# A 31-tap convolution by two token phases, its stream through DRAM, and the pool map folded into a weight

### Which function is being tuned?

```python
h = jnp.einsum("btd,de->bte", x, w_in)                 # 1024 -> 4608
a_bg, a_cg, a_v, a_z, b_v, b_g, b_z, c_u, c_z = jnp.split(h, splits, axis=-1)   # 512 each
y_a = a_bg * causal_depthwise_conv(a_cg * a_v, conv_a_w, conv_a_b)   # 3 taps
y_a = y_a * jax.nn.silu(a_z)
u_b = b_v * jax.nn.sigmoid(b_g)                        # the gated stream
u_b = causal_depthwise_conv(u_b, conv_b_w, conv_b_b)   # 31 taps, 512 channels
u_b = jax.nn.silu(layer_norm(u_b, ln_b_g, ln_b_b))
y_b = u_b * jax.nn.silu(b_z)
p = multiscale_causal_pool(c_u)      # trailing mean over 2, 4, 8, 16 tokens, minus the token
p = jnp.einsum("btgc,gcd->btgd", p, pool_w) + pool_b   # 128 x 128 for each of 4 groups
y_c = p.reshape(bsz, t, W_C) * pool_scale
y_c = y_c * jax.nn.silu(c_z)
out = jnp.einsum("bte,ed->btd", jnp.concatenate([y_a, y_b, y_c], axis=-1), w_out)
return layer_norm(DEEPNORM_ALPHA * x + out, ln_g, ln_b)
```

### What was edited?

The convolution takes two token phases at once. A weight's 128 rows are 16 channels by 2 phases (even, odd tokens) by 4 shifts of two tokens; its 32 columns are 16 channels by 2 phases. A matmul over n/2 token pairs then serves eight tap positions and both phases, and four in a row make the 31 taps; a group of 128 channels is done in two halves (`r`) of 64.

The gated stream is written by phase to a DRAM tensor (`ustream`) when a tile's gate is done, and when all tiles of a channel group are there, four DMAs for each half read it from DRAM with its shifts. There are three stream buffers, each a half. The convolution leaves PSUM into `cbt`, and DMAs copy it from there to the rows of `cb`, by phase within each tile.

The pool map is multiplied into the pool input's weight by eight matmuls of 128 columns for each group in the first unit of a layer (`fold`); ScalarE writes the product over the weight in its ring slot, and a DMA stores it in DRAM for the layer's second unit, which loads it from there. The matmul behind the scan and the ScalarE copy behind it are gone, and the scale moves into the copy out of the projection, the bias into the last product.

```diff
+PIECES = ([(0, 1), (2,)], [(0, 1)], [(0, 1, 2)], [(0, 1)])
...
-    def conv(u, g, t):
-        n = UNIT_TILES[u][t][1]
-        it = P.add("cv", (u, g, t), 8 * (n + 50), hold=int(1.7 * US))
...
+    def conv(u, g, r):
+        h = 2 * (4 * u + g) + r
+
+        def go():
+            due = P.col
+            if h >= 3:
+                due = P.cv_end[h - 3] + int(12.0 * US) if h - 3 in P.cv_end else P.col + US
+            if h and h - 1 not in P.cv_end:
+                due = max(due, P.col + US)
+            if due > P.col:
+                P.wait_for(due, go)
+                return
+            for p, tl in enumerate(PIECES[u]):
+                n = sum(UNIT_TILES[u][t][1] for t in tl) // 2
+                it = P.add("cv", (u, g, r, p), 4 * (n + 40), hold=int(1.4 * US))
...
+        return go
...
+        if t == len(UNIT_TILES[u]) - 1:
+            for r in range(2):
+                P.u_free = max(b.end + int(4.2 * US), P.u_free) + int(3.0 * US)
+                P.wait_for(P.u_free + int(10.0 * US), conv(u, g, r))
+
+    def fold(u, i):
+        for h in range(2):
+            P.add("fo", (u, i, h), 4 * 150, hold=int(1.5 * US))
 
     def A_step(u, g, t):
...
+        if u % 2 == 0 and g == 3:
+            fold(u, t)
 
     def C_step(u, i, t):
-        it = group("Cu", u, i, t, int(1.8 * US))
+        group("Cu", u, i, t, int(1.8 * US))
         group("Cz", u, i, t, int(1.6 * US))
-        n = UNIT_TILES[u][t][1]
-        P.wait_for(it.end + int(7 * US), lambda: P.add("pp", (u, i, t), n + 6, hold=int(1.7 * US)))
+        if u % 2 == 0 and (i, t) == (1, 0):
+            fold(u, 3)
...
+    ud_d = nc.dram_tensor("ustream", [NL, 4, 128, 2, TOK // 2], BF16, kind="Internal").ap()
+    wf_d = nc.dram_tensor("wfold", [NL, 4, 128, 1024], BF16, kind="Internal").ap()
...
+        ub = sb("ub", [128, 3, 512], BF16)
+        cbt = sb("cbt", [128, 3, 512], BF16)
...
+        U = [bank_u[:, 1080 * i:1080 * i + 1080].bitcast(BF16) for i in range(3)]
...
             def conv(it):
+                u, g, r, p = it.key
+                q, h = 4 * u + g, u_half(u, g, r)
                 po = bank(it)
                 pe.wait_ge(sem["diag"], q + 1)
-                pe.wait_ge(d_u[uslot[it.key]], d_u_at[it.key])
-                for j in range(8):
+                pe.wait_ge(d_u[h % 3], 64 * (h // 3 + 1))
+                w = pairs(u) + 12
+                uv = U[h % 3][:, 0:4 * w].rearrange("p (s c) -> p s c", s=4)
+                tl = PIECES[u][p]
+                n = sum(UNIT_TILES[u][t][1] for t in tl) // 2
+                b = (UNIT_TILES[u][tl[0]][0] - UNIT_TILES[u][0][0]) // 2
+                for j in range(4):
                     for s4 in range(4):
-                        o = mm(po[32 * s4:32 * s4 + 32, 0:n], lhsT=Lm[:, q % 2, s4, j, :], rhs=uv[:, s4, d + 4 * j:d + 4 * j + n],
-                               start=(j == 0), stop=(j == 7), tile_position=(0, 32 * s4))
+                        o = mm(po[32 * s4:32 * s4 + 32, 0:n], lhsT=Lm[:, q % 2, 4 * r + s4, j, :], rhs=uv[:, s4, b + 4 * j:b + 4 * j + n],
+                               start=(j == 0), stop=(j == 3), tile_position=(0, 32 * s4))
                 o.then_inc(sem["cv"], 1)
...
-            def pool_product(it):
...
-                mm(po[:, 0:n], lhsT=pw[:, u // 2, CG[i], :], rhs=dpl[c % 2][:, 0:n], start=True, stop=True).then_inc(sem["pp"], 1)
+                pe.wait_ge(d_w[k % NSLOT], 16 * (k // NSLOT + 1))
+                for j in range(4):
+                    o = mm(po[:, 128 * j:128 * j + 128], lhsT=wrg[:, k % NSLOT, 4 * h + j, :], rhs=pw[:, u // 2, CG[i], :], start=True, stop=True)
+                o.then_inc(sem["fo"], 1)
...
+                    u, g, r, p = k
+                    m = num["cv", k]
+                    n = sum(UNIT_TILES[u][t][1] for t in PIECES[u][p]) // 2
                     act.wait_ge(sem["d_par"] if u < 2 else sem["d_parb"], 16)
-                    act.wait_ge(sem["cv"], num["cv", k])
-                    run(cb[:, g, off:off + n], ps[P.at["cv", k].bank][:, 0:n], AF.Identity, "cbe", scale=0.5, bias=pcol(u // 2, g, 4))
+                    if m > 3:
+                        act.wait_ge(d_cb[m % 3], d_cb_at[m - 3])
+                    act.wait_ge(sem["cv"], m)
+                    run(cbt[:, m % 3, 0:n], ps[P.at["cv", k].bank][:, 0:n], AF.Identity, "cbe", scale=0.5, bias=pcol(u // 2, g, 4 + 5 * r))
...
-                    run(uac[:, i % 2, c:c + n], ps[P.at["Cu", k].bank][:, 0:n], AF.Copy, "cua", scale=(0.5 if POOL_W[CG[i]] == 2 else 1.0))
+                    run(uac[:, i % 2, c:c + n], ps[P.at["Cu", k].bank][:, 0:n], AF.Identity, "cua", scale=psc[:, u // 2, CG[i]:CG[i] + 1])
...
-                elif stage == "qpp":
-                    u, i, t = k
-                    n = UNIT_TILES[u][t][1]
-                    m = num["Cu", k]
-                    act.wait_ge(sem["yC"], m - 2)
-                    act.wait_ge(sem["kb"], 2)
-                    act.wait_ge(sem["pp"], m)
-                    run(qp[m % 2][:, 0:n], ps[P.at["pp", k].bank][:, 0:n], AF.Identity, "qpp", scale=pcol(u // 2, CG[i], 8), bias=bsc[:, u // 2, CG[i]:CG[i] + 1])
+                elif stage == "fld":
+                    u, i, h = k
+                    act.wait_ge(sem["fo"], num["fo", k])
+                    run(wrg[:, wfirst[u, 28 + 2 * i] % NSLOT, 4 * h:4 * h + 4, :].rearrange("p k c -> p (k c)"), ps[P.at["fo", k].bank][:], AF.Copy, "fld")
...
+                    n, m = reach(u, t, 32)[1], num["Bg", k]
+                    if m > 3:
+                        dve.wait_ge(d_us[m % 3], 16 * ((m - 1) // 3))
                     dve.wait_ge(sem["gate"], m)
-                    stt_(ub[:, g % 2, c:c + n], sgc[:, m % 2, 0:n], 1.0, ps[P.at["Bv", k].bank][:, 0:n], ALU.add, ALU.mult, "glu")
...
+                    stt_(yb[:, 8 + CG[i], off:off + n], qp[m % 2][:, 0:n], bsc[:, u // 2, CG[i]:CG[i] + 1], sC[m % 3][:, 0:n], ALU.add, ALU.mult, "yC")
...
+            src = w_in_d[u // 2, ci]
+            if u % 2 and ci >= 28 and ci % 2 == 0:
+                i = (ci - 28) // 2
+                pool.wait_ge(d_wf[i], 16 * (u // 2 + 1))
+                src = wf_d[u // 2, i]
+            pool.h.dma_start(out=wrg[:, k % NSLOT].rearrange("p k c -> p (k c)"), in_=src).then_inc(d_w[k % NSLOT], 16)
...
+            for u in range(4):
+                for g in range(4):
+                    for r in range(2):
+                        h = u_half(u, g, r)
+                        at = end("Bg", last(u, g)) + us(3.6 + 0.1 * r)
+                        if h >= 3:
+                            at = max(at, P.cv_end[h - 3] + us(0.9))
+                        stages.append((at, 0, "ud", (u, g, r)))
             for k in tiles["Bg"]:
-                stages.append((end("Bg", k) + us(1.5), 0, "ud", k))
+                stages.append((end("Bg", k) + us(1.4), 0, "us", k))
+            for k in tiles["cv"]:
+                stages.append((end("cv", k) + us(0.7), 0, "cbd", k))
+            for it in P.items:
+                if it.kind == "fo" and it.key[2]:
+                    stages.append((it.end + us(0.9), 0, "wf", it.key[0:2]))
...
+                    u, g, r = k
+                    h = u_half(u, g, r)
+                    w = pairs(u) + 12
+                    b0 = (UNIT_TILES[u][0][0] - 30) // 2
+                    if h >= 3:
+                        sp.wait_ge(sem["cv"], cv_last[h - 3])
+                    if u > 0 and 2 * g + r < 3:
+                        sp.wait_ge(sem["yC"], total["C", u - 1])
+                    m = num["Bg", last(u, g)]
+                    for x in range(max(1, m - 2), m + 1):
+                        sp.wait_ge(d_us[x % 3], 16 * ((x + 2) // 3))
+                    for s4 in range(4):
+                        c = 64 * r + 16 * s4
+                        src = ud_d[u // 2, g, c:c + 16, 0, b0:b0 + w]
+                        src = bass.AP(src.tensor, src.offset, [[TOK // 2, 32], [1, 4], [1, w]])
+                        d.dma_start(out=U[h % 3][:, s4 * w:s4 * w + w], in_=src).then_inc(d_u[h % 3], 16)
+                elif stage == "us":
                     u, g, t = k
                     tok, n, _ = reach(u, t, 32)
...
-                    uv = (U1 if u % 2 else U0)[i][:, 0:4 * w].rearrange("p (s c) -> p s c", s=4)
-                    for s4 in range(4):
-                        src = ub[32 * s4:32 * s4 + 32, g % 2, src_c:src_c + w]
-                        src = bass.AP(src.tensor, src.offset, [src.ap[0], [1, 4], [1, w]])
-                        d.dma_start(out=uv[:, s4, :], in_=src).then_inc(d_u[i], 16)
+                    m = num["Bg", k]
+                    sp.wait_ge(sem["glu"], m)
+                    d.dma_start(out=ud_d[u // 2, g, :, :, tok // 2:(tok + n) // 2], in_=ub[:, m % 3, 0:n].rearrange("p (o b) -> p o b", o=2)).then_inc(d_us[m % 3], 16)
+                elif stage == "wf":
+                    u, i = k
+                    sp.wait_ge(sem["fld"], num["fo", (u, i, 1)])
```

(103 more changed lines are left out.)

148 lines of the change are left out of this document (48 added, 100 removed), and 2 rows, old and new, of the table names.

### What did one profiled run look like?

One profiled execution on the slowest core, in us unless ns is written; L12 is line 12 of the kernel. 1 busy time (PEld: TensorE's weight loads), 2 busy tenths in 40 slices (PEclk: granted clock), 3 DMA queues, 4 the chain that ended last, 5 costly groups with the idle time before them and its releaser, 6 DMA issues.

```text
span 804.6 us, 15460 instructions; the slowest of 8 cores (801.2 to 804.6 us)
## 1 busy us (share of the span) xinstructions
PE 773.6 (96%) x5290; PEld 414.7 (52%) x5290; DVE 476.5 (59%) x802; ACT 310.5 (39%) x536; POOL 164.2 (20%) x246
## 2 busy tenths in 40 slices
PE   8999789999999999999999999999999999999994
PEld 7556456664444444445555566666444444444441
DVE  0222466874665468774455557887456646867568
ACT  1133276453231375444222258545211136634330
POOL 5101013211122211111222221411111221110091
PEclk9999899999999999999999999999999999999998
DMA  8988949996698775463698896995667755360052
GB/s 118 185 161 147 231 71 131 157 167 109 155 220 175 157 180 86 60 93 58 138 185 185 187 207 121 143 169 83 111 158 166 178 132 133 55 92 1 1 183 105
DMA packets 76604, 108.53 MB, mean 135 GB/s; under 512 B 24112, under 2 KB 45536, under 8 KB 76016
## 3 DMA queue, kind: packets, MB, share of 16 engines
q0 software_dynamic: 29072, 61.33, 47.0%
q1 hardware_dynamic: 47456, 46.20, 22.5%
HBM read 116.78 MB, written 16.78 MB: 166 GB/s over the span
## 4 chain that ended last, share of the span: by engine, by line
PE 76%; DMA 7%; DVE 5%; issue 4%; ACT 4%; SPq 2%; POOL 1%; DVEq 0%; ACTq 0%; POOLq 0%
PE ps L511 50%; PE ps L580 18%; PE ps L527 6%; DMA ucq<-ub 3%; DMA xT<-xint 3%; SPq L1273 2%; ACT L616 1%; DMA par<-params 1%; ACT sgc L616 1%; PE ps L555 1%; DVE sgc L810 1%; DVE xT L810 1%; DVE Xn L813 1%; DVE Rb L810 1%; DVE uac L813 1%
## 5 line engine op out<-in xcount | busy, mean ns | idle before, releaser
L511 PE MATMUL ps<-xT,wrg 128*128 128x512 bf16 (+6 forms) x2880 | 530.3, 339 | 6.2 <-DMA xT<-xint 4.2
L511 PEld LDWEIGHTS ps<-xT,wrg 128*128 128x128 bf16 x2880 | 279.8, 98 | 238.0 <-issue 16.2
L580 PE MATMUL ps<-wo,yb 128*128 128x512 bf16 x768 | 178.5, 379 | 0.0
L1150 POOL DMA_DIRECT2D wrg<-w_in_r x144 | 77.2, 538 | 435.7 <-PE ps L511 424.7
L580 PEld LDWEIGHTS ps<-wo,yb 128*128 128x128 bf16 x768 | 75.1, 98 | 86.0 <-issue 0.4
L810 DVE SCALAR_TENSOR_TENSOR Rb<-Rb,ps 128x512 f32<-128x512 f32 (+1 forms) x59 | 40.2, 681 | 79.4 <-PE ps L580 78.4
L810 DVE SCALAR_TENSOR_TENSOR sgc<-uac,par,sgc 128x384 f32<-128x384 f32 (+3 forms) x80 | 51.7, 647 | 34.6 <-ACT sgc L616 30.4
L616 ACT ACTIVATE sgc<-ps 128x384 f32<-128x384 f32 (+3 forms) x40 | 20.8, 520 | 133.0 <-PE ps L511 131.1
L527 PE MATMUL ps<-ucq,Lm 128*32 128x384 bf16 (+3 forms) x1280 | 62.0, 347 | 8.5 <-DVE sA L813 5.0
L810 DVE SCALAR_TENSOR_TENSOR Rb<-Rb,mv,lnbc_s 128x1024 f32<-128x1024 f32 x48 | 61.5, 1280 | 7.4 <-POOL mv L1162 6.2
L810 DVE SCALAR_TENSOR_TENSOR ub<-sgc,ps 128x384 bf16<-128x384 f32 (+3 forms) x40 | 23.4, 588 | 49.0 <-ACT sgc L616 49.0
(11 more groups left out here) (85 smaller groups left out, 513.6 us busy)
## 6 DMA issues: line engine op xcount, KB each, us to landing
wrg<-w_in_r POOLq DMA_DIRECT2D x144, 256.0 KB, 5.7
ucq<-ub SPq DMA_DIRECT2D x64, 135.0 KB, 4.3
Rb<-xin SPq DMA_DIRECT2D x16, 512.0 KB, 6.6
x1s<-Rb POOLq DMA_DIRECT2D x16, 512.0 KB, 5.6
Rb<-x1s SPq DMA_DIRECT2D x13, 512.0 KB, 4.4
ucq<-ub SPq DMA_DIRECT2D x64, 103.0 KB, 5.1
wo<-w_out_r POOLq DMA_DIRECT2D x24, 256.0 KB, 11.6
out<-Rb POOLq DMA_DIRECT2D x8, 512.0 KB, 4.8
```

Of the source, the lines that this page charges most:

```text
L511: o = mm(p[:, 0:n], lhsT=wrg[:, k % NSLOT, kk, :], rhs=xT(kk, tok, n), start=(kk == 0), stop=(kk == 7))
L580: o = mm(po[0:n, :], lhsT=yb[:, ec, off:off + n], rhs=wo[:, ec, 512 * h:512 * h + 512], start=(idx == 0), stop=(idx == 11))
L1150: pool.h.dma_start(out=wrg[:, k % NSLOT].rearrange("p k c -> p (k c)"), in_=w_in_d[u // 2, ci]).then_inc(d_w[k % NSLOT], 16)
```

### How fast was the old version?

| | |
|---|---|
| time, median of 3 runs | 805.7 us (805.37 to 807.72) |
| the profiled execution | 806.17 us, its span 804.6 us (cores 801.2 to 804.6) |
| TensorE busy | 773.6 us, 96% of the span |
| VectorE, ScalarE, GpSimd busy | 476.5, 310.5, 164.2 us |
| granted TensorE clock, mean of a core | 0.989 to 0.994 |
| busy share of the 16 DMA engines | queue of GpSimd 47.0%, queue of SyncE 22.5% of the span |
| chain that ended last, by engine | PE 76%, DMA 7%, DVE 5%, issue 4%, ACT 4%, SPq 2% |

### What happened to the run time?

New time over old: 1.0062, so slower.

The changed kernel takes 811.7 us against 806.2 us of the kernel before, medians of 20 runs each; the ratio is 1.0062 (95% interval 1.0048 to 1.0076). It is slower by 0.6%. The profiled execution of the changed kernel took 806.2 us, the shortest of its runs, so its rows show the waits rather too small than too large.

What follows compares the result with a forecast made beforehand. The prediction took TensorE to bound the kernel (busy 773.6 of 804.6 us). From 805.7 us it took 35 us of TensorE work and added 7 us of waiting, giving about 778 us, range 767 to 795.

Steps and rivals of the forecast that it cites:

- 35 us less work on TensorE: On TensorE: about 31 us off the convolution and 8 us of pool matmuls removed, 4 us of fold matmuls added.
- 7 us more waiting: TensorE's new waiting, expected at 5 to 8 us, entered as 7 us in the forecast sum.
- TensorE bounds the kernel: Whole kernel: TensorE busy 773.6 of 804.6 us, so work leaving it shortens the run unless new transfers make it wait.
- 31 were counted: Convolution on TensorE, 62.0 us in all: half the passes over the same streamed columns, about 31 us less.
- fold matmuls, counted at 4 us: Added on TensorE: 64 matmuls of 128 columns, each a quarter of a 512-column matmul, 4 us, estimated.
- The fold in all: Pool map on TensorE: pool matmuls removed, counted as 8 us, against fold matmuls added, 4 us.
- 5 to 8 us of new waiting: TensorE in the first unit and through SyncE's longer in-order queue; elsewhere the 11 us trip hidden within some 17 us.
- The rival that the forecast named: SyncE's in-order queue: 32 halves each stall TensorE 1.4 us, 45 us, time about 815 us; slower given 0.11.
- the 3.6 us that TensorE waited for its stream before: TensorE's wait for the convolution's stream in the kernel before, cited as a sign that TensorE bounds the kernel.

### Why was the prediction wrong?

The forecast was 778 us, 28 us less than before: 35 us less work on TensorE, 7 us more waiting. Measured were 811.7 us against 806.2, 5.5 us more.

That TensorE bounds the kernel, and that work taken off it shortens the run unless it must wait, was right. The work did leave, if less of it: 35 us were counted, and the mean busy time of the eight cores fell by 28.7 us, from 772.2 us before the change to 743.5 us in a run that takes most of the waits away. The convolution gave 26.7 us of that (62.0 to 35.3 us) where 31 were counted. Half the columns is not half the time; a fixed part of some 0.2 us for each of its 40 runs of matmuls would account for it, an estimate (twice 35.3 less 62.0 is 8.6 us, over 40). The fold matmuls, counted at 4 us (which follows from 0.23 us for a 512-column matmul, the forecast's own division, and not from the 0.21 named beside it), took 5.0. The fold in all gave 2.0 us where 4 were counted: done alone in the kernel before it lowered the mean busy time from 772.1 to 770.1 us, and its one time, 808.6 us against 806.0, shows no gain at all.

The step that failed is the one that counted 5 to 8 us of new waiting, because store, load and gate make some 11 us and the plan leaves 17. Measured were 18.7 us of new idle time in the mean core, even in the shortest run. The forecast added up median landing times, as if each transfer went out at once and landed as usual. They do not: the stream's stores, the loads that depend on them, the convolution's copies into `cb`, the residual rows and the transposes are all issued by SyncE in order, and a load at the head that waits for its store holds everything behind it. SyncE stood 71.9 us in such waits. In the worst stretch of one core a store went out 8.3 us after its data was written, landed 9.4 us later, and the trip took 27 us. And with the stores sent from another queue, so that nothing held one, a trip still took 20.6 us: 6.4 us for the store to land, 5.2 us to issue eight loads, 9.3 us for the last to land.

This wait of each load for its own store, held in SyncE's one queue and slow to land, is the main cause of the measured outcome: taken away, it gives 16.6 us. TensorE's mean idle time rose from 30.7 to 49.4 us and the granted clock fell from 0.991 to 0.980, in the stretches that have the stops; and as each core stops at other places, the slowest lay 6.8 us above the mean instead of 1.7. It is shown by undoing it. With the 20 transposes of that queue replaced by plain copies, the changed kernel took 800.2 us; this second cause, some 13 us by the ratios where the kernel before loses some 2 us to the same transposes, stood in the forecast at nothing, and whether it acts through the queue is not shown. With, besides, each load waiting for the store of the group before instead of its own, and every transfer kept, it took 783.6 us, 16.6 us less, and TensorE's mean idle time was 33.4 us. With, instead, only the stream's stores and the copies into `cb` moved to ScalarE's queue, it took 790.6 us: 9.6 us of the loss was these stores and copies held in SyncE's queue. The remaining 7 us are in part the bare trip through DRAM, as the 20.6 us show; how much of them stays open. With transposes and wait both gone the kernel stands at 0.969 of the kernel before, near the 0.966 that was forecast (778 of 805.7). A plan with 8 us more lag removed the direct waits for the stream (0.9 us left in the slowest core) and yet gained only about 4 us, with waits for the queue's other transfers in their place.

On the place of these waits the Trainium skill, page "DMA: Bandwidth & Descriptors", section "Anatomy of one DMA — SWDGE (gpsimd) path", says that DMA engines do not wait on semaphores and that any semaphore wait happens on the issuing sequencer before dispatch. The section is about GpSimd's DMAs; for SyncE's the trace agrees: the 71.9 us are SyncE's own.

The rival that the forecast named, SyncE's queue in which one late piece holds all behind it, was the right mechanism, priced at 815 us with 32 equal stops of 1.4 us, 45 us in all. That 815 lies so near the measured 811.7 is in part luck: the stops were in fact few and long (seven for the stream in the slowest core, 21.3 us), mean idle time grew by 18.7 us and not by 45, and the missing work, the lower clock and the spread of the cores made up the rest. Slower was given a chance of 0.11, and the forecast leaned on the 3.6 us that TensorE waited for its stream before. But a stream copy of the kernel before depends on no other transfer, so that number said nothing of a load that must wait for a store. And the forecast reasoned on one core, while the metric is the slowest of eight.

That the clock falls by the new matmuls themselves would have been another reading. It falls away: the same matmuls ran at a mean clock of 0.989 once the stops were gone.

### What carries over to other kernels?

Before a copy is split into a store and a load that depends on it, look at what else its queue must issue while the load waits at the head. Give the dependent load a queue in which no due work stands behind it (moving 120 stores and copies away gave 9.6 us here), or set it behind work that is ready, and price the trip by delay to issue, landing and issue again in the busiest stretch, not by median landings. Where the metric is the slowest of several cores, a wait that falls differently on each costs more than its mean.

### What did the runs show of the hardware that was not expected?

- To issue a DMA held SyncE for a median 0.60 us (0.51 to 2.04 us over the 128 stream loads of the changed kernel), a transposing one for 1.5 us, once for 7.2 us. The eight loads of two halves took 5.45 us to issue.
- Moving 120 of SyncE's transfers to ScalarE's queue took 9.6 us off the kernel (800.2 to 790.6 us). The Trainium skill, page "DMA: Bandwidth & Descriptors", section "Issuing engines are not separate DMA queues", says that starting DMAs from several engines saves only the sequencer's time to start them, usually small. Here the saving was not small. The time to start them alone is some 70 us of SyncE (an estimate: 120 at 0.56 to 0.60 us), and a transfer that waits at the head also holds what stands behind it; the run does not separate the two.
- Stops of TensorE cost twice. Between 60 and 100 us, after and between stops of 1.4 to 5.5 us, its granted clock was 0.84 in the slowest core (0.91 in the slowest core before the change), so part of that stretch ran at 1.2 GHz in place of 2.4 GHz.
- The 20 transposing DMAs that cost the kernel before 0.3% cost the changed kernel 1.6%, in whose queue transfers depend on each other; that this dependence is the reason is not shown.
- A store of 128 KB to DRAM that went out at once took 6.4 us to land, and the last of eight loads behind it 9.3 us, where the medians of that run were 5.2 and 3.9 us; the run had the stores and the copies into `cb` on ScalarE's queue.
